# Weight casts queued in two groups behind the first loads; three groups of row loads moved from GpSimd's queue to SyncE's

## The diff under test

All 56 casts are issued early: eight as soon as the three constants of `const_in` and the first `wu_in` loads (`g1p` and the 2 MB `w_u`) have landed, and the other 48 in one go when the first four casts have landed. No cast stands among the `b_part` steps, the attention or tile 0's F any more, and `paced_casts` goes. Tile 1's rows, the two norm gains `g2t` and `gft` and tile 0's residual rows are issued by SyncE (`next_x` ahead of the tables, `first_residual` ahead of weight load 13); the semaphore counts that wait for them are changed to fit.

```diff
--- before.py
+++ after.py
@@ -869,11 +869,6 @@
             cols = 1024 if n in (home["fd", 0, 5], home["fd", 1, 5]) else 2048
             e.dma_start(out=wcast[n][:, 0:cols], in_=wst[n][:, 0:cols]).then_inc(S["cast%d" % (n // 4)], 16)
 
-        def paced_casts(e, n):
-            if n % 4 == 0:
-                e.wait_ge(S["cast%d" % (n // 4 - 1)], 64)
-            cast(e, n); cast(e, n + 1)
-
         def pro_pool(e):
             def tt(o, a, b, how, name):
                 if count[name]:
@@ -900,24 +895,26 @@
                 tt(w1, UTR[:, :, 0:n], endi, ALU.mult, "phasor"); tt(w2, UTI[:, :, 0:n], endr, ALU.mult, "phasor")
                 tt(UTI[:, :, n:2 * n], w1, w2, ALU.add, "phasor")
 
-            for n in range(6):
+            e.wait_ge(S["const_in"], 48)
+            e.wait_ge(S["wu_in"], 32)
+            for n in range(8):
                 cast(e, n)
             e.memset(KD[:, :, 0:7, :], 0.0).then_inc(S["zeros"], 1)
+            e.wait_ge(S["cast0"], 64)
+            for n in range(8, NCAST):
+                cast(e, n)
             e.wait_ge(S["powers"], mark.powers)
             e.wait_ge(S["disc"], mark.bb)
             for q in range(4):
                 b_part(q)
-                cast(e, 6 + 2 * q); cast(e, 7 + 2 * q)
             e.wait_ge(S["phasor0"], 2)
-            for n in (1, 2, 4, 8, 16, 32):
-                phasor(n)
+            for i in range(6):
+                phasor(1 << i)
             e.tensor_copy(out=Rtab, in_=R8.unsqueeze(2).broadcast_to([128, 16, 64])).then_inc(S["table"], 1)
             e.wait_ge(S["table"], 1)
             e.memset(Rtab[:, :, 0], 0.0).then_inc(S["table"], 1)
-            for n in range(14, 24):
-                cast(e, n)
-
-        sem("xsm_in", *["x1_in%d" % j for j in range(5)], *["y_out%d" % j for j in range(5)], *["w_in%d" % i for i in range(8)], "const2_in",
+
+        sem("xsm_in", "x1_first", *["x1_in%d" % j for j in range(5)], *["y_out%d" % j for j in range(5)], *["w_in%d" % i for i in range(8)], "const2_in",
             "init", "st_one", "sq1", "rms1", "rin", "xn2", "xT1", "qkc", "rope", "kwin_f", "qT", "kslot", "mx", "exp", "den", "pn", "pt", "attn",
             "gate", "mix", "res", "sq2", "rms2", "h2T", "th", "hT", "down", "sqf", "rmsf", "yn", "kv_out",
             "smp_kv", "smp_ld", "kst", "smx", "sex", "spn", "spt", "sat", "sa",
@@ -1141,6 +1138,19 @@
 
         mk = {}
 
+        def next_x(e):
+            for key in first_attn(1):
+                e.wait_ge(S["xn2"], ring_no[("XT",) + x_before(x_no[key])] + 1)
+                e.dma_start(out=xs_f[key[1]], in_=xrow(row0_at(key))).then_inc(S["x_in%d" % key[1]], 16)
+            for dst, src in ((g2t, g2b), (gft, gfb)):
+                e.dma_start(out=dst, in_=src).then_inc(S["const2_in"], 16)
+
+        def first_residual(e):
+            ps_full(e, ("V2", 0, 3))
+            e.wait_ge(S["wb_out"], 32)
+            for j in range(4):
+                e.dma_start(out=x1_rows(j), in_=xrow(j * 128)).then_inc(S["x1_first"], 16)
+
         def main_sp(e):
             pro_sp(e)
             for n, key in enumerate(wkeys):
@@ -1148,16 +1158,16 @@
                     own_x(e)
                     ps_full(e, "kv0")
                 elif n == 5:
+                    next_x(e)
                     pro_sp_tables(e)
+                elif n == 13:
+                    first_residual(e)
                 elif key == ("wb", 1, 0):
                     e.wait_ge(S["wb_out"], 32)
                 elif key == ("fg", 2, 6):
                     e.wait_ge(S["kwin_f"], mk["kwin_smp"])
                     e.dma_start(out=kws_o[:, 127, :], in_=kvf2[0][0:NS, 0:128]).then_inc(S["smp_kv"], 16)
                     e.dma_start(out=vws_o[:, 127, :], in_=kvf2[0][0:NS, 128:256]).then_inc(S["smp_kv"], 16)
-                if n == 11:
-                    for dst, src in ((g2t, g2b), (gft, gfb)):
-                        e.dma_start(out=dst, in_=src).then_inc(S["const2_in"], 16)
                 if key == ("fd", 2, 1, 4):
                     e.wait_ge(S["smp"], mark.hn)
                     e.dma_start(out=sres_o, in_=s1).then_inc(S["smp_out"], 16)
@@ -1182,8 +1192,6 @@
             e.wait_ge(S["w_in%d" % slot], wparts[key])
             return WR[slot]
 
-        LATE_CASTS = [(48,), (50,), (52,), (54,)]
-
         def main_pool(e):
             def row_norm(b, kv):
                 sl = slice(4 * kv, 4 * kv + 4)
@@ -1201,20 +1209,10 @@
             for j in range(4):
                 row_norm(j, 0)
                 row_norm(j, 1)
-                for n in range(24 + 3 * j, 27 + 3 * j):
-                    cast(e, n)
 
             def residual(ti, j):
                 e.dma_start(out=x1_rows(j)[0:NS if j == 4 else 128, :], in_=xrow(TOK if j == 4 else ti * 512 + j * 128)).then_inc(S["x1_in%d" % j], 16)
 
-            ps_full(e, ("V2", 0, 3))
-            e.wait_ge(S["wb_out"], 32)
-            for j in range(4):
-                residual(0, j)
-            for key in first_attn(1):
-                x_load(key)
-            for n in range(36, 48, 2):
-                paced_casts(e, n)
             for ti in range(4):
                 if ti < 2:
                     for key in first_attn(ti + 2)[0:4]:
@@ -1246,9 +1244,6 @@
                             ps_full(e, "usT")
                             e.dma_start(out=h0r, in_=sre_l).then_inc(S["h0_in"], 16)
                             e.dma_start(out=h0i, in_=sim_l).then_inc(S["h0_in"], 16)
-                        if ti == 0:
-                            for n in LATE_CASTS[i]:
-                                paced_casts(e, n)
                 if ti == 1:
                     e.dma_start(out=kws_o[:, 0:127, :], in_=kwin[:, 1:128, :]).then_inc(S["win_out"], 16)
                     e.dma_start(out=vws_o[:, 0:127, :], in_=vwin[:, 1:128, :]).then_inc(S["win_out"], 16)
@@ -1530,7 +1525,10 @@
                 for (g0, rows, j) in tsubs(ti):
                     for hf in range(2):
                         ps = ps_full(e, ("o", ti, j, hf))
-                        e.wait_ge(S["x1_in%d" % j], 16 if j == 4 else 16 * (ti + 1))
+                        if ti:
+                            e.wait_ge(S["x1_in%d" % j], 16 if j == 4 else 16 * ti)
+                        else:
+                            e.wait_ge(S["x1_first"], 64)
                         xv = x1_rows(j)[0:rows, hf * 512:(hf + 1) * 512]
                         did(e.scalar_tensor_tensor(out=xv, in0=ps[0:rows, :], scalar=0.5, in1=xv, op0=ALU.mult, op1=ALU.add), "res")
                         freed["o", ti, j, hf] = ("res", count["res"])
@@ -1696,7 +1694,7 @@
                 if key[1] == 4:
                     e.wait_ge(S["xsm_in"], 16)
                 else:
-                    e.wait_ge(*((S["xa_in%d" % (n % 4)], 16 * (n // 4)) if ti_of(key) else (S["x_in%d" % n], (80, 80, 64, 64)[n])))
+                    e.wait_ge(*((S["xa_in%d" % (n % 4)], 16 * (n // 4 - 1)) if ti_of(key) > 1 else (S["x_in%d" % (n % 4)], (80, 80, 64, 64)[n % 4] + 16 * ti_of(key))))
                 if key == (0, 0):
                     e.wait_ge(S["st_one"], 3)
                 squares_done(e)
```

## What the kernel has to compute

```python
def hybrid_layer(x, ...):
    h = rms_norm(x, norm1_g)
    proj = h @ w_in                       # q | k | v | u | gates
    attn_out = sliding_window_attention(rope(q), rope(k), v, sinks)   # window 128
    ssm_out = s5_branch(u, ...)           # diagonal complex state space, then GELU and GLU
    merged = (sigmoid(gates[..., :D]) * (attn_out @ w_branch_attn)
              + sigmoid(gates[..., D:]) * (ssm_out @ w_branch_ssm))
    x = x + merged @ w_out
    h2 = rms_norm(x, norm2_g)
    x = x + (silu(h2 @ w_ffn_gate) * (h2 @ w_ffn_up)) @ w_ffn_down
    return x, ...
# then a final rms_norm; k and v windows and the S5 states are outputs too
```

## Where the time went without the edit

| | before |
|---|---|
| median of 3 runs | 1351.33 us |
| profiled execution's own time | 1341.98 us |
| its span on the slowest core (core 2) | 1340.4 us |
| spans of the 8 cores | 1326.0 to 1340.4 us |
| PE busy / DVE busy | 1019.3 us (76%) / 711.1 us (53%) |
| SyncE's DMA queue q1 / GpSimd's q0, share of 16 engines | 34.2% / 24.7% |
| PE busy, span's 300 to 340 us | 0.00 us |
| PE busy, span's 700 to 1340 us | 566.82 us |

### Profiler output for the unedited kernel

The page is one execution under the profiler, slowest core; times in us unless marked ns, Lnnn a source line. Parts: engine busy times, 40 slices in busy tenths (PEclk is TensorE's granted clock), DMA queues, the critical chain, the costliest instruction groups (busy, mean ns, idle before and its releaser), DMA issues.

```text
span 1340.4 us, 23071 instructions; the slowest of 8 cores (1326.0 to 1340.4 us)
## 1 busy us (share of the span) xinstructions
PE 1019.3 (76%) x7218; PEld 583.0 (43%) x7294; DVE 711.1 (53%) x1356; ACT 491.1 (37%) x1022; POOL 201.6 (15%) x216
## 2 busy tenths in 40 slices
PE   0356573440665999898999989869999897879994
PEld 0133461220222664343466444326544446648842
DVE  0684787750233445765554685545366865444432
ACT  0648432430323444216364411526354225332201
POOL 1054466330001021101001110101121001000000
PEclk9978785565778999899999999889999988989998
DMA  8757238999999657656653465546343345424421
GB/s 102 224 126 191 64 74 155 135 125 129 267 174 167 226 152 154 178 182 207 216 173 127 147 167 183 205 150 131 132 145 119 120 153 187 159 88 134 150 87 65
DMA packets 61428, 203.36 MB, mean 152 GB/s; under 512 B 17488, under 2 KB 18928, under 8 KB 60288
## 3 DMA queue, kind: packets, MB, share of 16 engines
q1 hardware_dynamic: 48416, 146.25, 34.2%
q0 software_dynamic: 12896, 55.63, 24.7%
HBM read 220.52 MB, written 43.19 MB: 197 GB/s over the span
## 4 chain that ended last, share of the span: by engine, by line
PE 56%; DVE 15%; DMA 9%; issue 8%; ACT 5%; another core or an unknown queue 4%; DVEq 1%; POOL 1%; SPq 0%; ACTq 0%; POOLq 0%
PE ps L2336 20%; PE ps L2301 10%; PE ps L2386 8%; DMA arena<-wcast 5%; DVE arena L451 4%; PE vv L2049 3%; PE ps L2314 3%; DMA arena<-cim_l 2%; PE ps L2370 2%; PE vv L2156 2%; DVE arena L1337 1%; ACT arena L1775 1%; ACT arena L1968 1%; PE vv L2134 1%
## 5 line engine op out<-in xcount | busy, mean ns | idle before, releaser
L2336 PE MATMUL ps<-arena 128*128 128x512 bf16 (+1 forms) x1726 | 314.8, 342 | 3.5 <-issue 1.4
L2336 PEld LDWEIGHTS ps<-arena 128*128 128x128 bf16 x1760 | 171.9, 99 | 134.5 <-issue 9.8
L2301 PE MATMUL ps<-arena 128*128 128x512 bf16 (+1 forms) x788 | 156.7, 355 | 87.6 <-DMA arena<-wcast 59.9
L2301 PEld LDWEIGHTS ps<-arena 128*128 128x128 bf16 x800 | 80.9, 102 | 157.8 <-issue 102.3
L2386 PE MATMUL ps<-arena 128*128 128x512 bf16 (+1 forms) x622 | 143.6, 389 | 5.0 <-DVE arena L1592 3.2
L1558 DVE SCALAR_TENSOR_TENSOR arena<-arena,ps 128x512 f32<-128x512 f32 (+1 forms) x110 | 64.1, 583 | 108.0 <-ACT arena L1893 105.8
L1893 ACT ACTIVATE arena<-ps 128x512 f32<-128x512 f32 (+1 forms) x110 | 56.7, 515 | 163.4 <-PE ps L2336 159.2
L1193 POOL TENSOR_TENSOR arena<-arena 128x1024 bf16<-128x1024 f32 x32 | 61.4, 1921 | 343.1 <-DVE arena L1350 343.1
L1506 DVE SCALAR_TENSOR_TENSOR arena<-arena,ps 128x512 f32<-128x512 f32 (+1 forms) x40 | 23.4, 584 | 151.9 <-PE ps L2301 110.8
L2386 PEld LDWEIGHTS ps<-arena 128*128 128x128 bf16 (+1 forms) x638 | 62.6, 100 | 82.2 <-issue 13.4
L1592 DVE SCALAR_TENSOR_TENSOR arena<-ps,arena 128x512 f32<-128x512 f32 (+1 forms) x92 | 60.9, 687 | 68.0 <-PE ps L2386 51.4
(11 more groups left out here) (278 smaller groups left out, 1454.2 us busy)
## 6 DMA issues: line engine op xcount, KB each, us to landing
arena<-wcast SPq DMA_DIRECT2D x238, 512.0 KB, 4.8
wcast<-wst POOLq DMA_DIRECT2D x54, 512.0 KB, 23.8
arena<-xo POOLq DMA_DIRECT2D x28, 512.0 KB, 11.2
y<-arena POOLq DMA_DIRECT2D x16, 512.0 KB, 3.0
arena<-xp SPq DMA_DIRECT2D x14, 512.0 KB, 3.9
arena<-w_u SPq DMA_DIRECT2D x1, 2048.0 KB, 37.6
arena<-xo SPq DMA_DIRECT2D x4, 512.0 KB, 10.6
wcast<-arena SPq DMA_DIRECT2D x4, 512.0 KB, 5.2
```

Source lines behind the costliest of these rows:

```text
L2301: ins = e.matmul(ps[:, 0:n], lhsT=w[:, kc, dc], rhs=x[:, kc, c0:c0 + n], start=(kc == 0), stop=(kc == nk - 1))
L2336: ins = e.matmul(ps[:, 0:n], lhsT=w[:, kc, ff * 128:(ff + 1) * 128], rhs=h2T[:, kc, lc:lc + n], start=(kc == 0), stop=(kc == 7))
```

## On the chip

Run time went up by 8.7%.

The changed kernel takes 1466.8 us (median of 4 runs, 1466.1 to 1468.6) against 1351.2 us: 1.0866 times as long, 95% interval 1.0844 to 1.0887, or 115.6 us more. One of the four runs before, 1468.5 us, fell into a slower state of the chip and is left out of the ratio; no run of the changed kernel did. Forecast were 1418 us and a range up to 1465 us.

The account below looks back on a forecast made before the run. Up to tile 0's F it took DMA engines as much as TensorE to bound the kernel; F starting 72 us later, less some 5 us given back in F, made 1351.3 + 67 = about 1418 us, 8 in 10 between 1345 and 1465 us.

Parts of the forecast that it names:

- While casts are queued, SyncE's queue gets 40 GB/s, 13 us for 512 KB: Prologue: beside queued casts SyncE's queue moves 2.42 MB in 60 us, 40 GB/s, or 13 us per 512 KB load.
- The last of tile 0's own rows land at about 318 us: Prologue: tile 0's last own rows land at about 318 us instead of 122.5 us.
- my sum of 23 loads at 13 us: SyncE's queue: about 23 loads of 512 KB stand ahead of tile 0's last own rows, 299 us in all.
- Some 15 us of table work are done meanwhile: Own rows to tile 0's F: some 15 us of the 219.8 us of work is table work done meanwhile.
- The 108.8 us of waits for weights go: Own rows to tile 0's F: waits for weights (48.2, 25.0, 35.6 us) go, as casts end before M needs weights.
- Without late casts, F (gate and up) gives back 5 us: Tile 0's F: it runs without late casts, which gives back some 5 us.
- the forecast's 67 us: Whole kernel: the net loss added to 1351.3 us, with F 72 us later and some 5 us given back.
- The six first casts no longer stand ahead of the parameters: Prologue start: six first casts no longer precede the parameters, which came at 37.0 us before; no gain was put in the sum.
- The rival: the rows keep their pace and the time is 1295 us: Prologue: rows keep pace; early start gives 15 us, weight waits shrink 40 us; about 1295 us; over 2% faster: 0.17.

## Afterwards

### Why the prediction had the direction right and the size wrong

**The main cause of the 115.6 us.** 48 casts in one go on GpSimd's queue starve SyncE's queue, which brings the rows that the whole prologue waits for. From 47 to 300 us SyncE's queue moved 4.76 MB (18.8 GB/s), tile 0's own rows landed at 326 us instead of 122.5 us, and of these 203 us M (gates and branches) and O (output projection) of tile 0, which had waited for weights before, gave 83 us back. Three runs show it. With only the one go undone the kernel took 1350.4 us. With only the row loads moved and the casts as before it took 1358.0 us, 1.0034 times before. With the go kept, but the bf16 copies padded so that each cast is written in pieces of 4 KB, it took 1346.3 us (one run).

**Why SyncE's queue gets so little.** What is left to it follows the size of the casts' packets. In the changed kernel the queues moved 1689 and 1531 packets in the same 253 us, of 15.2 and 3.1 KB on average; with the same go issued behind the own rows it was 1543 to 1550 in 218 us; with the copies written row by row 5564 to 4267 in 230 us, of 3.6 and 3.1 KB, and SyncE's rate rose from 18.8 to 56.8 GB/s. The casts' average mixes small packets with large ones of about 33 KB (an estimate: 25.59 MB over the 778 packets of 8 KB or more); in the run written row by row only 14 of 9845 packets were that large. The Trainium skill, page "DMA: Bandwidth & Descriptors", section "Queues, rings and completion order", says that each DMA engine goes round the queues that have work, a whole packet at a time; by that rule a queue's share goes with the size of its packets. The traces agree where all casts are queued at once: about one packet for one, 1.3 for one with the small packets, and nine tenths of the time to the queue with the large ones. The same page, section "SWDGE vs HWDGE vs iDMA", has packets preferably at most 4096 B long; the profile counts 15.2 KB for the mean packet of these casts, and the measurement decides.

**The steps, one by one.** That the casts starve the rows was right. The step that failed by most is the subtraction of all 108.8 us of waits; behind it come the table work done meanwhile and the work from F on, while the landing of the rows came out near the forecast by luck.

- *While casts are queued, SyncE's queue gets 40 GB/s, 13 us for 512 KB.* It was 18.8 GB/s, 28 us. I took the rate from 60 us of the kernel before (215 to 275 us), in which SyncE's queue had 655 packets to the casts' 336, about two for one. Close behind, from 278 to 334 us, the same trace has 396 to 390 and 1.44 MB, 25.7 GB/s. Why the first stretch was served better is not settled. The mechanism was right, the rate was off by two.
- *The last of tile 0's own rows land at about 318 us.* They landed at 326 us, 8 us later, but not by my sum of 23 loads at 13 us. Before the casts had the engines, SyncE's queue moved 5.54 MB in the 26 us from 4 to 30 us (with `w_u`, 2 MB); it moved 4.76 MB, as much as some 9 loads, from 47 to 300 us; the rest came fast when the go ran out (0.59 MB of casts were left at 300 us). The end of the go set the time, not the rate. That the two errors, a rate too high by two and too many loads counted at it, cancelled was luck.
- *Some 15 us of table work are done meanwhile.* Nothing was gained: from own rows to M it took 173.1 us before and 173.3 us after. One reason shows: in its second `b_part` (a step of the S5 tables) GpSimd waited 231.9 us for TensorE, which waited for the rows. This term was 15 us too good.
- *The 108.8 us of waits for weights go.* M and O shrank from 155.5 us to 72.4 us, by 83.1 us. TensorE alone has 69.6 us of work there at the full clock, so they could never shrink to 155.5 - 108.8 = 46.7 us: the waits on the chain ran in part beside TensorE's work (35.6 us were put down to a load from 400 us on while TensorE worked on O from 411.8 us). In the kernel before TensorE was busy for 79.6 us of the 155.5 us, so only 75.9 us could be idle time; that fell to 2.8 us, and its work took 10 us less at the full clock than at the mean granted clock of 0.74. This term was 25.7 us too good, and it is the largest error.
- *Without late casts, F (gate and up) gives back 5 us.* From F's start to the end it took 889.3 us before and 893.8 us after: 9.5 us too good. In the changed kernel and its four variants this part took 893 to 896 us; what the 4.5 us are is open.

The errors add up to 8 + 15 + 25.7 + 9.5 = 58 us, and with the forecast's 67 us to the 125.3 us between the two profiled spans. (The medians lie 115.6 us apart, since the profiled execution of the kernel before was 9 us under its median.)

- *The six first casts no longer stand ahead of the parameters, which counted for nothing in the sum.* The last parameter load took 4.5 us to land instead of 32.3 us, and it brought nothing, since the rows were what the prologue then waited for.
- *The rival: the rows keep their pace and the time is 1295 us.* They did not, and even where they nearly did it would not have come to that: with the go undone, the parameters were early, but the first eight casts then held the prologue's blocks for 38.7 us, and the time was 1350.4 us.

**What F's start tells.** Since 889 to 896 us follow it in every kernel, it tells the time to within some 7 us:

| kernel | own rows issued or landed | F starts | span |
|---|---|---|---|
| before | landed 122.5 us | 451.1 us | 1340.4 us |
| only the rows moved | landed 126.2 us | 462.5 us | 1356.3 us |
| one go undone | issued by 116.3 us | 451.6 us | 1348.1 us |
| go kept, casts written row by row | landed 211.4 us | 452.1 us | 1344.8 us |
| go behind the own rows | issued by 108.4 us | 491.5 us | 1384.6 us |
| changed | landed 326.0 us | 571.9 us | 1465.7 us |

### What to carry to other kernels

Before many transfers are queued at once "out of the way", count what the other queue must bring while they run, and look at the size of the packets on each queue and not only at the free share of the engines: here the DMA engines had room in the prologue (0.63 of their time from 37 to 122.5 us was used) and the change still lost 115.6 us. Where bulk and urgent transfers must share the engines, give the bulk small packets: 64 unused elements at the end of each row brought 18.8 GB/s to 56.8 GB/s for the urgent queue and cost the bulk one 13% of its rate (101 to 88 GB/s written). That undid the loss and no more: 1346.3 us is not below the lowest run of the kernel before, 1345.4 us, and whether that kernel would gain from small packets was not tried. And waits on a chain are not to be subtracted in full from a stretch: the floor is the busy time of its busiest engine, TensorE's 69.6 us in M and O here.

### What was not expected of the hardware

- Beside a full cast queue one block of the other rows, 512 KB, took 206.2 us to land and the next 216.9 us (both issued between 30 and 60 us); in the kernel before the median of such blocks issued from 40 to 130 us was 3.7 us.
- Small transfers fare worst, which fits a turn for each small packet: two of 120 KB took 153 us beside the go and 5.5 us in the kernel before. Even beside casts written row by row SyncE's queue, when it had small pieces to move (280 to 325 us), had as many packets as the casts, 1202 to 1286, but only 1.36 MB.
- The issuing engine is held up too: in the run with the go behind the own rows two issues of SyncE, 0.6 and 0.9 us in the kernel before, took 38.8 and 40.7 us.
